# GpSimd takes the squares of x, the key's rotation and one output pair in a two-block transformer kernel

## The chip, the cores and the metric

The kernel runs on one core of one Trainium2 chip. The metric is the device time of one execution in microseconds (us); lower is better. The core's engines, as the profile names them: PE (TensorE, with PEld for its weight loads), DVE (VectorE), ACT (ScalarE), POOL (GpSimd) and SP (SyncE, which issues all DMAs here; SPq is its queue).

## The reference, cut to what matters

A sequence of 256 tokens of width 1024 goes through three transformer layers and a final norm, all in float32. Only the beginning and the end matter here. The beginning, for the input `x`:

```python
h = rms_norm(x, attn_pre_g[0])
a = h @ w_a                                   # 1024 -> 384 + 256 + 64
cq, ckv, kr = split(a, [384, 640])
q  = (rms_norm(cq,  g_q)  @ w_uq)             # 8 heads of 128 plain + 64 rotated
kv = (rms_norm(ckv, g_kv) @ w_ukv)            # 8 heads of 128 key + 128 value
q_rope, k_rope = apply_rope(q[..., 128:], cos, sin), apply_rope(kr, cos, sin)
s = (q_nope @ k_nope.T + q_rope @ k_rope.T) * scale
```

The end: `out = rms_norm(x6, g_final)`, where x6 is the sum after the last feed-forward layer. `rms_norm(x, g)` is x / sqrt(mean(x²) + eps) * g over the 1024 features of a token.

## The kernel before, in words

All activations lie transposed, features on 128 partitions and the 256 tokens along the row, so that x is eight tiles of 128x256. A float32 product is made of three fast ones: each weight and each activation is split into a high part that the fast format holds exactly (made by ACT, a copy that rounds) and a low part (made by DVE, the difference), and PE adds high·high, high·low and low·high. Weights come from memory in pieces of 16 tiles of 128x128 through four raw buffers (`raw`), in the fixed order of `PIECES`. For weight piece w, `hi_part` (ACT, L1017) makes a half of its 16 tiles and `lo_part` (DVE, L1507) a quarter; PE waits for the quarter that it reads. This is named "w4 quarter 2" and the like below. Pieces w0 to w2 hold `w_a`, w3 to w7 the matrices `w_uq` and `w_ukv` ("mla").

The five engines run five programs written out by hand, each in its own fixed order, tied by semaphores. Nothing is reordered at run time: an instruction that waits holds up all that stand behind it on its engine.

The start goes like this. SP asks for x and the first weights in six blocks (L476); block b holds both for one or two of the eight feature tiles. **The lead** (`first_lead`, L568 to L578) makes four output tiles of `h @ w_a` at once: for each feature tile k, PE runs four products with the high parts, four with x's low part (DVE, `x_low`, L1548), four with the weight's low part (DVE, L1507). Between those DVE makes the angles of the rotation (`angle`, L1673 to L1686). Then come the last two tiles of `w_a` (wa 4, and wa 5, which is the key's rotated part), the first tiles of `w_ukv` (wuk) and `w_uq` (wuq), and so on in the order of `_order0`.

The norms are not applied to `h`: the products run on unnormed values, and the factor 1/rms is multiplied in later. Its sum of squares over the features is a product with a matrix of ones. For x: ACT squares four pairs of tiles (`x0_square`, L1137), DVE adds them up (`square_sum`, L1537) and folds the halves (`fold`, L1543), and PE sums over partitions (`sums`, L694). For kv and q, ACT squares the two or three tiles out of PSUM (`bank_squares`, L1147) and PE sums each by a product of its own and adds a share of x's sum for eps (`low_rank_sums`, L720). These sums stand in PE's order before wuq 6. `rms` (ACT, L1045 and L1048) makes the three factors.

The key: ACT copies wa 5 from its PSUM bank to `K` (L1182), SP issues four DMAs that exchange the halves (L485), and DVE multiplies and adds (`key_rope`, L1611 to L1620). The bank counts as free only from the first of these DVE operations (`S.rot_k`, event `("wa", 5)`), and wuq 6 is what takes that bank next. The query's first two tiles go the same way (L1186, L485, `query_rope`, L1637 to L1641). The first attention scores (L750) need all of this.

The end: after the last product DVE adds x6's last tile (L2059), ACT squares it, PE sums, ACT makes the factor (L1045, L1048), DVE multiplies four pairs of tiles by it (L2127), and SP stores each pair (L518) and waits for the last.

Of the kernel before, what the change touches and what calls it, by code (L numbers as in the profile page):

```python
# [13 lines left out]
T = 256  # L14
P = 128
# [302 lines left out]
def build(nc, a):  # L318
    ctx = ExitStack()
    with ctx:  # L320
# [134 lines left out]
        S.rot_k = signal("key_rope_made")  # L455
        S.swap = signal("rope_halves_swapped")
# [3 lines left out]
        S.result = signal("result_made")  # L460

# [10 lines left out]
        def sync_program(e, counted):  # L472
# [43 lines left out]
            for j in range(0, 8, 2):  # L516
                q.wait_ge(S.result, j)
                e.dma_start(a["out"][:, j:j + 2, :], yb[:, j:j + 2, :]).then_inc(S.out_stored.tick(j), 16)  # L518
            q.wait_ge(S.out_stored, 6)
# [3 lines left out]
        def tensor_program(e, counted):  # L523
# [187 lines left out]

            def low_rank_sums(s, b):

                out = take(b, S.act_tmp, ("log", s))
                bank_of["sums", s] = b
                q.wait_ge(S.square, (s, "all"))
                q.wait_ge(S.sqsum, ("x0", "sum"))
                terms = [(ones, src) for src in low_squares[s]] + [(shares[s], sqacc[0][:, 0:T])]
                for i, (fixed, src) in enumerate(terms):
                    m = e.matmul(out[:, 0:T], fixed[:, :], src, start=i == 0, stop=True, skip_group_check=True)  # L720
                m.then_inc(S.sums.tick(s), 1)
# [74 lines left out]
            tiles("wa", 5, 1, 8, hh, hl, "h0", 3, S.rot_k)  # L796
# [7 lines left out]
            for step, i in _order0():  # L804
# [8 lines left out]
                elif step == "wuq":  # L813
                    n, k = i // 3, i % 3
                    if i == 6:
                        sums("x0", 7, acc=1)
                        low_rank_sums("kv", 6)
                        low_rank_sums("q", 5)
                    if n % 2 == 0 and k == 0:
                        bank_of["wuq", n] = (2, 3, 1, 2, 0, 2)[n // 2]  # L820
                        take(bank_of["wuq", n], S.dve_out, ("wuq", n))
                    q.wait_ge(S.xlo, ("cq", 2 + k))
                    product("wuq", i, banks[bank_of["wuq", n - n % 2]][:, (n % 2) * T:(n % 2 + 1) * T], cqh[:, 2:5, :],
                            cql[:, 2:5, :], k, k == 0, k == 2, ("wuq", n - 1) if n % 2 == 1 and k == 2 else None)
                elif step == "wuv":
                    g, k, tb = i // 4, i // 2 % 2, i % 2
                    if i == 0:
                        norm_columns("kv", 7)
                    if k == 0:
                        bank_of["wuv", g, tb] = ((0, 6), (7, 3))[g][tb]  # L830
                        take(bank_of["wuv", g, tb], S.act_out, ("wuv", g, tb))
                    token_block("wuv", g, 2, cqh, cql, k, tb)
                elif step == "wo0":
                    out_chunk("wo0", i, A0.oh, A0.ol, "o0")
                elif step == "scores":
                    q.wait_ge(S.dve_out, ("wuk", 2 * i))
                    q.wait_ge(S.dve_out, ("wuq", (2, 4, 8, 10)[i]))
                    q.wait_ge(S.rot_k, "k")
                    q.wait_ge(S.rot, ("q", i // 2))
                    scores("o0", i, mla_parts(i), (4, 5))  # L840
                elif step == "turn":
                    turn("o0", A0, *i, (5, 6)[i[1]])
                elif step == "values":
                    values("o0", A0, i, P, A0.PT[i % 2], ("wuv", i // 2, 1), S.soft, ("o0", "turned", i, 1), 7)
# [151 lines left out]
        def scalar_program(e, counted):  # L996
# [138 lines left out]
            def x0_square(i):  # L1135
                into = sqacc[0][:, :] if i == 0 else sqv[i]
                e.activation(into.rearrange("p (a b) -> p a b", a=2), x0[:, 2 * i:2 * i + 2, :], ACT.Square).then_inc(  # L1137
                    S.square.tick(("x0", i)), 1)

# [18 lines left out]
            x0_square(0)  # L1158
            x0_square(1)
# [5 lines left out]
            x0_square(2)  # L1165
            q.wait_ge(S.trig, "abs")
            e.activation(cosb, tmp[0][:, :], ACT.Sin, scale=-1.0, bias=epsc[:, 1:2]).then_inc(S.trig.tick("cos"), 1)
            hi_part(3)
# [4 lines left out]
            hi_part(4)  # L1173
# [5 lines left out]
            x0_square(3)  # L1179
            hi_part(4)  # L1180
            q.wait_ge(S.gemm, ("wa", 5))
            e.activation(A0.K[:, 8, :], banks[bank_of["wa", 5]][:, 0:T], ACT.Copy).then_inc(S.rope_raw.tick("key"), 1)  # L1182
            log_tables()
            hi_part(5)
            q.wait_ge(S.gemm, ("wuq", 0))
            e.activation(A0.Q[:, 8:10, :], pair(banks[bank_of["wuq", 0]]), ACT.Copy).then_inc(S.rope_raw.tick("query"), 1)  # L1186
            hi_part(5)
            rms("x0")
            rms("kv")
            rms("q")  # L1190

# [287 lines left out]
            rms("x6")  # L1479
# [3 lines left out]
        def vector_program(e, counted):  # L1483
# [122 lines left out]
            def key_rope():  # L1606

                to = A0.K[:, 8, :]
                q.wait_ge(S.trig, "cos")
                q.wait_ge(S.swap_in["key"], "rows")  # L1610
                e.tensor_tensor(to, to, cosb, ALU.mult).then_inc(S.rot_k.tick("cosines", ("wa", 5)), 1)  # L1611
                e.tensor_tensor(tmp[3][:, :], tmp[3][:, :], sinb, ALU.mult).then_inc(S.rot_k.tick("sines"), 1)
                q.wait_ge(S.rot_k, "sines")
                e.tensor_tensor(to, to, tmp[3][:, :], ALU.add).then_inc(S.rot_k.tick("turned"), 1)

            def key_rope_scaled():
                to = A0.K[:, 8, :]
                q.wait_ge(S.rot_k, "turned")
                q.wait_ge(S.rms, "x0")
                e.tensor_tensor(to, to, Rs[0][:, 0:T], ALU.mult).then_inc(S.rot_k.tick("k"), 1)  # L1620
# [72 lines left out]
            for k in range(8):  # L1693
                x_low(k)
                lo_part(2)
                if k >= 2:
                    angle(k - 2)
            angle(6)
            angle(7)
            square_sum("x0", 1, sqv[1])  # L1700
            lo_part(3)
            lo_part(3)
            square_sum("x0", 2, sqv[2])
            lo_part(3)
            lo_part(3)
# [12 lines left out]
            lo_part(4)  # L1718
            lo_part(4)
# [3 lines left out]
            square_sum("x0", 3, sqv[3])  # L1723
            fold("x0")
            for _ in range(4):
                lo_part(5)
            lo_part(5)
            lo_part(5)
            key_rope()
            key_rope_scaled()  # L1730
            scaled_out("wuk", 0, 2, Rs[1], "kv", lambda m: A0.K[:, m, :])

            for step, i in _order0():
# [7 lines left out]
                elif step == "wuq":  # L1741
                    if i % 2 == 1 and i % 6 != 5 and i > 6:
                        lo_part(_mla_used(step, i) + SPLIT)
                    if i % 6 == 5:
                        n = i // 6 * 2
                        if n == 0:
                            query_tables()
                            scaled_out("wuq", 2, 2, Rs[2], "q", lambda m: A0.Q[:, QCHUNK[m], :])
                        if n in (0, 6):
                            query_rope(n)  # L1750
                        elif n != 2:
                            scaled_out("wuq", n, 2, Rs[2], "q", lambda m: A0.Q[:, QCHUNK[m], :])
                        lo_part(_mla_used(step, i) + SPLIT)
# [370 lines left out]
            twice = Rs[0][:, 0:T].rearrange("p (a b) -> p a b", a=1).broadcast_to([P, 2, T])  # L2124
            for j in range(0, 8, 2):
# [5 lines left out]
        def gpsimd_program(e, counted):  # L2131
# [5 lines left out]
            for s in ("kv", "q"):  # L2137
# [10 lines left out]
                            channel_multiplier=1).then_inc(S.const.tick("ready"), 1)  # L2148
            q.wait_ge(S.relb_in, "relb")
# [19 lines left out]


# [151 lines left out]
```

## Time and profile before

| | |
|---|---|
| median of 3 runs | 961.05 us (961.02 to 961.13) |
| the profiled execution | 960.99 us, span of its trace 959.1 us |
| PE busy | 944.2 us, 98% of the span |
| DVE, ACT, POOL busy | 718.9 us (75%), 543.6 us (57%), 17.8 us (2%) |
| granted TensorE clock | 0.998 on the mean |

The span is from the first to the last instruction in the trace; the execution lasts 1.9 us longer. Busy shares tell which engine sets the pace over the whole kernel. A change at one place has to be read there: in the order of time, on each engine, and in what each idle time ended on.

### The profile page before, as it was taken

To read this page: it belongs to the slowest core of one execution; us is meant where nothing else is said; L and a number is where in the kernel's file an instruction comes from. 1 tells how busy PE (TensorE), PEld (TensorE's weight loads), DVE (VectorE), ACT (ScalarE), POOL (GpSimd) and SP (SyncE) were. 2 spreads that over 40 slices of the span, in tenths; PEclk is the share of its full clock that TensorE was granted. 3 is DMA by queue.
4 is the path that set the end of the run, shared out by engine and by line. 5 is a ranking of instruction groups with operands and counts; after the bars stand their busy time and mean duration, and the time that the engine had idled before them with its cause. 6 is when DMAs were issued, how large, how long until landed. Compare 5 with 4: busy or idle time off the path is not lost.

```text
span 959.1 us, 18737 instructions
## 1 busy us (share of the span) xinstructions
PE 944.2 (98%) x7890; PEld 911.9 (95%) x7890; DVE 718.9 (75%) x1332; ACT 543.6 (57%) x845; POOL 17.8 (2%) x51
## 2 busy tenths in 40 slices
PE   9999999999999999999999999999999999999997
PEld 9989999999998988899999998998999999999996
DVE  7875897787569777799888789655656789888653
ACT  7755654444447366565444554556756576766542
POOL 0000000000000000000000000000320000000000
PEclk9999999999999999999999999999999999999999
DMA  9645487667736734268768892653344636555621
GB/s 341 231 169 206 166 281 249 233 251 270 256 134 220 263 132 139 83 224 314 295 227 290 317 329 75 258 176 133 107 143 147 220 132 220 183 213 179 217 89 44
DMA packets 28259, 195.62 MB, mean 204 GB/s; under 512 B 3216, under 2 KB 3600, under 8 KB 5264
## 3 DMA queue, kind: packets, MB, share of 16 engines
q1 hardware_dynamic: 28176, 194.43, 57.3%
q8 instruction: 62, 1.02, 0.4%
q14 instruction: 21, 0.17, 0.1%
HBM read 192.98 MB, written 1.05 MB: 202 GB/s over the span
## 4 chain that ended last, share of the span: by engine, by line
PE 93%; ACT 3%; DVE 2%; DMA 1%; issue 1%; SPq 0%; POOL 0%; DVEq 0%; ACTq 0%
PE bank L548 26%; PE bank L549 25%; PE bank L554 25%; PE bank L750 2%; PE bank L776 2%; PE bank L592 2%; PE bank L603 2%; PE bank L597 1%; PE bank L760 1%; PE bank L631 1%; PE bank L637 1%; PE bank L632 1%; PE bank L669 1%; PE bank L675 1%; PE bank L670 1%; DMA s_front<-in_front 1%
## 5 line engine op out<-in xcount | busy, mean ns | idle before, releaser
L1507 DVE TENSOR_TENSOR s_wlo<-s_raw,s_whi 128x512 fp32r<-128x512 f32 (+1 forms) x354 | 364.4, 1070 | 121.9 <-ACT s_whi L1017 121.7
L1017 ACT ACTIVATE s_whi<-s_raw 128x1024 fp32r<-128x1024 f32 (+2 forms) x226 | 299.5, 1353 | 193.6 <-PE bank L554 187.3
L548 PE MATMUL bank<-s_hh,s_whi 128*128 128x256 f32 x1392 | 390.2, 280 | 1.3 <-DVE s_wlo L1507 1.0
L549 PE MATMUL bank<-s_hl,s_whi 128*128 128x256 f32 x1392 | 384.8, 276 | 0.0
L554 PE MATMUL bank<-s_hh,s_wlo 128*128 128x256 f32 x1383 | 382.2, 276 | 0.0
L548 PEld LDWEIGHTS bank<-s_hh,s_whi 128*128 128x128 f32 x1392 | 261.4, 188 | 6.6 <-issue 4.2
L549 PEld LDWEIGHTS bank<-s_hl,s_whi 128*128 128x128 f32 x1392 | 261.5, 188 | 0.1
L554 PEld LDWEIGHTS bank<-s_hh,s_wlo 128*128 128x128 f32 x1383 | 259.7, 188 | 0.0
L548 PE MATMUL bank<-s_ph,s_whi 128*128 128x256 f32 x528 | 145.9, 276 | 0.0
L549 PE MATMUL bank<-s_pl,s_whi 128*128 128x256 f32 x528 | 145.7, 276 | 0.0
L554 PE MATMUL bank<-s_ph,s_wlo 128*128 128x256 f32 x525 | 144.9, 276 | 0.0
L549 PEld LDWEIGHTS bank<-s_pl,s_whi 128*128 128x128 f32 x528 | 99.1, 188 | 0.0
L548 PEld LDWEIGHTS bank<-s_ph,s_whi 128*128 128x128 f32 x528 | 99.1, 188 | 0.0
L554 PEld LDWEIGHTS bank<-s_ph,s_wlo 128*128 128x128 f32 x525 | 98.5, 188 | 0.0
L1522 DVE CUSTOM_DVE_ANT_0 s_raw<-s_raw,s_adacc 128x1024 f32<-128x1024 f32 x48 | 56.7, 1218 | 0.0
L548 PE MATMUL bank<-s_oh,s_whi 128*128 128x256 f32 x128 | 36.5, 285 | 0.4 <-DVE s_ol L1589 0.4
L549 PE MATMUL bank<-s_ol,s_whi 128*128 128x256 f32 x128 | 35.5, 277 | 0.0
L554 PE MATMUL bank<-s_oh,s_wlo 128*128 128x256 f32 x126 | 34.9, 277 | 0.0
L1790 DVE TENSOR_TENSOR s_tmp<-bank,s_R 128x256 f32<-128x256 f32 x44 | 18.5, 420 | 20.1 <-PE bank L554 19.0
L592 PE MATMUL bank<-s_hh,s_whi 128*128 128x256 f32 x128 | 31.4, 281 | 2.2 <-ACT s_hh L1230 1.6
L2100 DVE SCALAR_TENSOR_TENSOR s_tmp<-bank,s_cols,s_tmp 128x255 f32<-128x255 f32 (+1 forms) x44 | 21.2, 482 | 16.2 <-ACT s_tmp L1450 15.4
L1061 ACT ACTIVATE s_S<-s_S,s_small 128x128 f32<-128x128 f32 x64 | 28.2, 448 | 4.3 <-DVE s_small L1569 4.3
(274 smaller groups left out, 1288.6 us busy)
## 6 DMA issues: line engine op xcount, KB each, us to landing
s_raw<-in_gu SPq DMA_DIRECT2D x44, 1024.0 KB, 5.0
s_raw<-in_dn SPq DMA_DIRECT2D x33, 1024.0 KB, 4.9
s_raw<-in_wada SPq DMA_DIRECT2D x24, 1024.0 KB, 5.2
s_raw<-in_up SPq DMA_DIRECT2D x22, 1024.0 KB, 4.9
s_raw<-in_wo SPq DMA_DIRECT2D x8, 1024.0 KB, 4.9
s_raw<-in_win_g SPq DMA_DIRECT2D x8, 1024.0 KB, 4.9
s_raw<-in_mla SPq DMA_DIRECT2D x4, 1024.0 KB, 13.9
s_raw<-in_wkv_v SPq DMA_DIRECT2D x4, 1024.0 KB, 5.7
```

What stands on the lines that cost most here:

```text
L548: e.matmul(out, hi, xh[:, k, :], start=first, stop=False, skip_group_check=True)
L549: e.matmul(out, hi, xl[:, k, :], start=False, stop=False, skip_group_check=True)
L554: m = e.matmul(out, lo, xh[:, k, :], start=False, stop=last, skip_group_check=True)
L592: e.matmul(out, hi, xh[:, k, :], start=k == 0 and j % 2 == 0, stop=False, skip_group_check=True)
L603: last = e.matmul(out, hi, xl[:, k, :], start=False, stop=k == nk - 1, skip_group_check=True)
L750: m = e.matmul(pair_banks[a][:, cols_], x[:, blk * P:(blk + 1) * P], y[:, 0:rows], start=i == 0 and blk == 0, stop=last, skip_group_check= ...
L776: m = e.matmul(out, v, probs[:, a, keys], start=first, stop=kb == 1, skip_group_check=True)
L1017: e.activation(whi[w % SPLIT][:, at], src, ACT.Copy).then_inc(S.hi.tick((w, c0)), 1)
L1061: m = e.activation(sc[:, at], sc[:, at], ACT.Exp, scale=scale, bias=w[:, 4 + i:5 + i], accum_out=w[:, 8 + i:9 + i])
L1507: e.tensor_tensor(wlo[s][:, at], src, whi[s][:, at].bitcast(F32), ALU.subtract).then_inc(S.lo.tick((i, j), (i, "all")), 1)
L1522: m = e.tensor_tensor_reduce(out=src, in0=src, in1=cact[:, :], scale=1.0, scalar=0.0, op0=ALU.mult, op1=ALU.add, accum_out=modv[:, j:j + 1])
L2100: e.scalar_tensor_tensor(out=v[:, shift:T], in0=bank[:, 0:T - shift], scalar=col(name, n), in1=v[:, shift:T], op0=ALU.mult, op1=ALU.add)
```

## The change

GpSimd now squares the four pairs of x, adds them and folds the sum (signal `x0_sum`); it later rotates the key, and it multiplies one of the four output pairs at the end. DVE adds up the squares of kv and of q (`low_squares_added`), so that PE needs two products for each of these sums where it needed three and four, and one of ACT's instructions, the copy of the key, is now what frees the bank of wa 5. The orders of ACT and DVE at the start are changed, the query's rotation on DVE now stands ahead of two quarters of w4, and the factor for the last pairs is written twice: to PSUM for DVE, then to SBUF for GpSimd.

```diff
             def low_rank_sums(s, b):
-                terms = [(ones, src) for src in low_squares[s]] + [(shares[s], sqacc[0][:, 0:T])]
-                for i, (fixed, src) in enumerate(terms):
-                    m = e.matmul(out[:, 0:T], fixed[:, :], src, start=i == 0, stop=True, skip_group_check=True)
+                q.wait_ge(S.x0_sum, "sum")
+                e.matmul(out[:, 0:T], shares[s][:, :], sqacc[0][:, 0:T], start=True, stop=True, skip_group_check=True)
+                q.wait_ge(S.sqsum, (s, "low"))
+                e.matmul(out[:, 0:T], ones[:, :], low_squares[s][0], start=False, stop=True, skip_group_check=True).then_inc(
...
-            tiles("wa", 5, 1, 8, hh, hl, "h0", 3, S.rot_k)
+            tiles("wa", 5, 1, 8, hh, hl, "h0", 3, S.rope_raw)
...
                     if i == 6:
-                        sums("x0", 7, acc=1)
                         low_rank_sums("kv", 6)
+                        x0_sums(7)
                         low_rank_sums("q", 5)
...
-            x0_square(0)
-            x0_square(1)
+            hi_part(3)
             hi_part(3)
...
-            x0_square(2)
             q.wait_ge(S.trig, "abs")
             e.activation(cosb, tmp[0][:, :], ACT.Sin, scale=-1.0, bias=epsc[:, 1:2]).then_inc(S.trig.tick("cos"), 1)
-            hi_part(3)
+            hi_part(4)
...
-            hi_part(4)
             bank_squares(2, yb[:, 0:2, :])
...
-            x0_square(3)
             hi_part(4)
             q.wait_ge(S.gemm, ("wa", 5))
-            e.activation(A0.K[:, 8, :], banks[bank_of["wa", 5]][:, 0:T], ACT.Copy).then_inc(S.rope_raw.tick("key"), 1)
+            e.activation(A0.K[:, 8, :], banks[bank_of["wa", 5]][:, 0:T], ACT.Copy).then_inc(S.rope_raw.tick("key", ("wa", 5)), 1)
+            hi_part(5)
             log_tables()
-            hi_part(5)
...
-            hi_part(5)
-            rms("x0")
             rms("kv")
             rms("q")
+            rms("x0")
+            hi_part(5)
...
-            rms("x6")
+            e.activation(banks[7][:, 0:T], logs[:, 0:T], ACT.Exp, scale=-0.5).then_inc(S.rms.tick("x6"), 1)
+            e.activation(Rs[0][:, 0:T], logs[:, 0:T], ACT.Exp, scale=-0.5).then_inc(S.rms.tick("x6 again"), 1)
...
+                e.tensor_tensor(terms[0], terms[0], terms[i], ALU.add).then_inc(S.sqsum.tick((s, "low")), 1)
...
+            lo_part(3)
             angle(6)
             angle(7)
-            square_sum("x0", 1, sqv[1])
-            lo_part(3)
-            lo_part(3)
-            square_sum("x0", 2, sqv[2])
-            lo_part(3)
-            lo_part(3)
+            for _ in range(3):
+                lo_part(3)
+            lo_part(4)
+            lo_part(4)
...
-            lo_part(4)
-            lo_part(4)
+            low_squares_added("kv", 1)
             low_rank_low(2, 2)
             low_rank_low(3, 2, True)
             low_rank_low(4, 4, True)
-            square_sum("x0", 3, sqv[3])
-            fold("x0")
-            for _ in range(4):
-                lo_part(5)
+            low_squares_added("q", 1)
+            lo_part(4)
+            low_squares_added("q", 2)
+            lo_part(4)
             lo_part(5)
             lo_part(5)
-            key_rope()
-            key_rope_scaled()
...
                             query_tables()
+                            query_rope(0)
+                            lo_part(5)
+                            lo_part(5)
                             scaled_out("wuq", 2, 2, Rs[2], "q", lambda m: A0.Q[:, QCHUNK[m], :])
...
-            twice = Rs[0][:, 0:T].rearrange("p (a b) -> p a b", a=1).broadcast_to([P, 2, T])
-            for j in range(0, 8, 2):
+            twice = banks[7][:, 0:T].rearrange("p (a b) -> p a b", a=1).broadcast_to([P, 2, T])
+            for j in (0, 2, 6):
...
+            for i in range(4):
+                q.wait_ge(S.first_in[BLOCK_OF[2 * i]], BLOCK_OF[2 * i])
+                q.wait_ge(S.first_in[BLOCK_OF[2 * i + 1]], BLOCK_OF[2 * i + 1])
+                e.tensor_tensor(to.rearrange("p (a b) -> p a b", a=2), x_, x_, ALU.mult).then_inc(
+                    S.x0_sum.tick(("square", i)), 1)
+                if i > 0:
+                    q.wait_ge(S.x0_sum, ("square", i))
+                    e.tensor_tensor(acc[:, :], acc[:, :], sqv[i], ALU.add).then_inc(S.x0_sum.tick(("added", i)), 1)
+            e.tensor_tensor(acc[:, 0:T], acc[:, 0:T], acc[:, T:2 * T], ALU.add).then_inc(S.x0_sum.tick("sum"), 1)
+            e.tensor_tensor(key, key, cosb, ALU.mult).then_inc(S.rot_k.tick("cosines"), 1)
+            e.tensor_tensor(tmp[3][:, :], tmp[3][:, :], sinb, ALU.mult).then_inc(S.rot_k.tick("sines"), 1)
+            e.tensor_tensor(key, key, tmp[3][:, :], ALU.add).then_inc(S.rot_k.tick("turned"), 1)
+            q.wait_ge(S.rms, "x0")
+            e.tensor_tensor(key, key, Rs[0][:, 0:T], ALU.mult).then_inc(S.rot_k.tick("k"), 1)
...
+            q.wait_ge(S.rms, "x6 again")
+            e.tensor_tensor(yb[:, 4:6, :], xT[:, 4:6, :], Rs[0][:, 0:T].rearrange("p (a b) -> p a b", a=1).broadcast_to([P, 2, T]),
+                            ALU.mult).then_inc(S.pool_result.tick(4), 1)
...
-            for j in range(0, 8, 2):
-                q.wait_ge(S.result, j)
+            for j in (0, 2, 6, 4):
+                q.wait_ge(S.pool_result if j == 4 else S.result, j)
```

## Rows read from the trace of the kernel before

**Rows 1.** The page: busy time of PE and DVE, share of the span, instructions.
```profile
PE 944.2 (98%) x7890; PEld 911.9 (95%) x7890; DVE 718.9 (75%) x1332; ACT 543.6 (57%) x845; POOL 17.8 (2%) x51
```

**Rows 2.** Windows of the start: length, busy us (instructions) per engine, PEclk, DMA share, GB/s.
```profile
6.00:17.20 11.20, 11.20 (x99) 11.05 (x97) 10.35 (x24) 8.89 (x18) 0.00 (x0) 1.00 1.02 410
```

**Rows 3.** Timeline of PE: start, us, line, op, out<-in, count, idle before and releaser.
```profile
16.65 0.62 PE L578 MATMUL bank<-s_hh,s_wlo 128*128 128x256 f32 x4
18.27 0.39 PE L548 MATMUL bank<-s_hh,s_whi 128*128 128x256 f32 x1 [1.01 <-DVE s_wlo L1507]
...
27.56 0.60 PE L694 MATMUL bank<-s_sqacc,s_ones 128*128 128x256 f32 x2
...
31.02 0.38 PE L548 MATMUL bank<-s_cqh,s_whi 128*128 128x256 f32 x1
...
37.27 2.33 PE L750 MATMUL bank<-s_K,s_Q 128*128 128x128 f32 x16
```

**Rows 4.** What PE's weight loads waited for, 0 to 60 us: total, times, longest.
```profile
PEld bank L548 <- DVE s_K L1611: 0.2, 1, 0.2
```

**Rows 5.** Timeline of DVE at the start.
```profile
15.21 0.68 DVE L1507 TENSOR_TENSOR s_wlo<-s_front,s_whi 128x512 fp32r<-128x512 f32 x1
15.81 0.88 DVE L1683 SCALAR_TENSOR_TENSOR s_tmp<-s_tmp 128x256 f32<-128x256 f32 x2
...
16.93 0.68 DVE L1537 TENSOR_TENSOR s_sqacc<-s_sqacc,s_V 128x512 f32<-128x512 f32 x1
17.53 1.28 DVE L1507 TENSOR_TENSOR s_wlo<-s_raw,s_whi 128x512 fp32r<-128x512 f32 x2
...
34.31 0.68 DVE L1637 TENSOR_TENSOR s_Q<-s_Q,s_tmp 128x512 f32<-128x512 f32 x1
```

**Rows 6.** Timeline of ACT at the start.
```profile
14.14 0.62 ACT L1137 ACTIVATE s_sqacc<-s_front 128x512 f32<-128x512 f32 x1
...
15.18 1.05 ACT L1017 ACTIVATE s_whi<-s_raw 128x1024 fp32r<-128x1024 f32 x1
...
27.77 0.60 ACT L1186 ACTIVATE s_Q<-bank 128x512 f32<-128x512 f32 x1
```

**Rows 7.** Timeline of POOL: alone, and beside DVE.
```profile
383.19 2.09 POOL L2152 TENSOR_SCALAR_AFFINE_SELECT s_bias<-s_bias 128x2048 f32<-128x2048 f32 x1 [290.98 <-DMA s_bias<-in_relm]
...
677.71 0.29 POOL L2156 TENSOR_SCALAR_AFFINE_SELECT s_PT<-s_PT 128x128 f32<-128x128 f32 x1
...
682.73 0.74 POOL L2158 TENSOR_SCALAR_AFFINE_SELECT s_S<-s_S 128x128 f32<-128x128 f32 x1
```

**Rows 8.** Timeline of DVE in the same stretches.
```profile
382.93 0.28 DVE L1581 TENSOR_SCALAR s_S<-s_S,s_small 128x128 f32<-128x128 f32 x1
383.39 1.97 DVE L1581 TENSOR_SCALAR s_S<-s_S,s_small 128x128 f32<-128x128 f32 x1
...
681.93 0.68 DVE L1507 TENSOR_TENSOR s_wlo<-s_raw,s_whi 128x512 fp32r<-128x512 f32 x1
682.53 0.78 DVE L1507 TENSOR_TENSOR s_wlo<-s_raw,s_whi 128x512 fp32r<-128x512 f32 x1
```

**Rows 9.** Timeline of SP: the exchange of halves, the weight piece between, the first store.
```profile
25.51 2.48 SPq L485 DMA_DIRECT2D s_tmp<-s_K  x4
28.04 1.31 SPq L502 DMA_DIRECT2D s_raw<-in_mla  x1
29.39 2.41 SPq L485 DMA_DIRECT2D s_tmp<-s_Q  x4
...
954.61 0.35 SPq L518 DMA_DIRECT2D out<-s_yb  x1
```

**Rows 10.** DMA issues, 0 to 60 us: KB each, median us to landing.
```profile
s_tmp<-s_Q SPq DMA_DIRECT2D x4, 64.0 KB, 2.2
```

**Rows 11.** DMA share, 954 to 959.12 us, in 40 slices of 0.128 us.
```profile
DMA  0000000000049998999999999999999881000000
```

**Rows 12.** Timeline of DVE at the end.
```profile
953.89 2.50 DVE L2127 TENSOR_TENSOR s_yb<-s_xT,s_R 128x512 f32<-128x512 f32 x4 [2.19 <-ACT s_R L1048]
```

## What was predicted before the change was run

> **What bounds the kernel now.** The page comes first: PE is busy for 944.2 us, 98% of the span [rows 1], so time can be won only where PE waits or computes less, and lost wherever PE is made to wait. The change touches two places, the first 40 us and the last 8, and I read both in the timelines.
>
> At the start, PE goes through the lead without idling: 11.20 us busy in the 11.20 us from 6.0 to 17.2 [rows 2]. The reader should see that DVE is nearly as full: 10.35 of the same 11.20 us, so 0.85 us free. And it runs only just ahead. For the last feature tile, PE starts its products with the weight's low part at 16.65 [rows 3]; DVE made that part from 15.21, and its next instruction starts at 15.81, 0.60 later [rows 5]. So the slack there is about 16.65 - 15.89 = 0.76 us, if the part is done at the recorded end (0.68 after its start). Right behind the lead stands PE's only longer wait, 1.01 us before 18.27, on the first quarter of w2 [rows 3]: ACT squares x first (from 14.14) and makes w2's high part only from 15.18 [rows 6], and DVE adds squares at 16.93 and makes the quarter at 17.53 [rows 5]. From there PE runs on; the eight sum products stand from 27.56 to 31.02 [rows 3], and the first product behind them finds its bank held 0.2 us longer by the key's rotation on DVE [rows 4].
>
> **The change part by part.**
>
> *Fewer sum products.* Eight become five. The eight take 31.02 - 27.56 = 3.46 us, 0.43 each [rows 3], all on PE's path: -1.3 us. Without the edit to the bank that gain would stop at DVE's rotation [rows 4]; with ACT's copy as the release it doesn't. The three additions on DVE that replace the products (128x256, half of a 128x512 one of 0.68 us [rows 5] and some overhead, so about 0.4 each) stand well before PE needs them and cost nothing by themselves; if that cover went, 1.2 us.
>
> *The squares leave ACT and DVE.* ACT loses four squares, 0.52 each by the starts 14.14 and the next but one at 15.18 [rows 6]; DVE loses three additions and the fold. By itself that removes the wait before 18.27: -1.0 us. The key's rotation leaves DVE too; DVE waits for the norm factors there, so that is worth nothing on PE's path.
>
> *The squares come to GpSimd.* This is the term that decides. GpSimd gets seven two-input instructions of 128x512 and one of 128x256, from the landing of the second block on, that is, inside the lead. No row shows such an instruction. But the rows show what GpSimd does to DVE when both read SBUF. GpSimd's 128x2048 pass from 383.19, 2.09 us long [rows 7], stops a 128x128 DVE instruction that takes 0.28 alone: 1.97, so 1.69 us longer [rows 8], or 0.82 ns per element. The 128x128 pass takes 0.29 alone and 0.74 beside DVE's low part [rows 7]; DVE's low part, two inputs in SBUF, takes 0.78 in place of 0.68 [rows 8], again 0.1 us for 128 elements. So they exclude each other: GpSimd waits for the DVE instruction under way, and then DVE waits while GpSimd reads. The same 0.8 ns holds for two very different sizes, so I scale by elements read. Everything that DVE does in the lead reads two SBUF inputs or is of the stopped kind.
>
> The price of one 128x512 instruction of two inputs: 512 elements twice, 2 x 512 x 0.82 = 0.84 us of DVE, if both inputs come through one after the other. The bounds are one pass, 0.42 us (or 0 if GpSimd always gave way, against rows 8), and 1.04 us, if not the reading but the whole instruction stops DVE (2.09 / 4 x 2). I take 0.84: it is nearest to what the rows measure, reading time, and there are two things to read. In all 7.5 x 0.84 = 6.3 us. DVE's idle time takes up 0.85 and its lead over PE 0.76, so the lead ends 6.3 - 1.6 = 4.7 us later. All of it falls in the lead: alternating with DVE instructions of 0.4 to 0.6 us, eight instructions from about 6 us on last to 17 or 18.
>
> Of these instructions the Trainium skill, GPSIMD Engine Reference, section 3.1, gives 4497 ns for 2048 elements, so an estimate of 1.12 us for 512; the sum by it would be 7.5 x 1.12 - 1.6 = 6.8 in place of 4.7, and the end near 966.7. The skill's SBUF — State Buffer, section "Who interferes with whom", says that a DVE instruction with two SBUF inputs and a GpSimd one that reads SBUF exclude each other for the whole instruction. That speaks against this change; rows 7 and 8 agree on the exclusion, but show 0.1 us of DVE lost to a pass of 0.29 us.
>
> Behind the late lead, DVE has two instructions ahead of PE's next need, a step of the angle and w2's first quarter (0.45 and 0.60 [rows 5]), while PE has one group of 0.45 us left: a wait of some 0.5 us in place of 1.01. So the gain of 1.0 shrinks to -0.6 (rounded up for the cold first product of 0.39 us in rows 3).
>
> *Query rotation ahead of two quarters of w4.* A moved step with a DMA behind it. DVE's rotation of the query waits for four DMAs that SP issues after ACT's copy; behind it now stand w4's quarters 2 and 3. From the end of wuq's first pair (27.56 in rows 3): copy done 0.7 later (27.77 plus 0.49 to 0.60 [rows 6]), the fourth issue starts 1.8 after that (2.41 for four [rows 9]), landing 2.2 later [rows 10], rotation 2.0 (three instructions like the one at 34.31, 0.68 [rows 5]), a quarter 0.6: 7.3 us. PE needs quarter 2 after five sum products (2.15) and 14 of the 18 tile products that stand between the sums and the first scores (37.27 - 31.02 = 6.25, 0.35 each [rows 3]: 4.9), so after 7.05. The wait is 0.3, plus up to 1.3 if the weight piece that SP issues between the two exchanges (1.31 [rows 9]) falls in between. I take +0.8. ACT's second half of w4 moves behind the three factors; by the same count it is ready before DVE asks for it.
>
> *The key on GpSimd.* Four instructions of half the size, 4 x 0.42 = 1.7 us of exclusion, while DVE waits for the factors; nothing, up to 0.8 if they meet DVE's quarters. PE needs the key at the first scores (37.27 [rows 3]), several us later.
>
> *The last pair.* DVE's four multiplications take 2.50 us [rows 12]; with three they would end 0.6 earlier. But the stores run back to back: the DMA share stands at 8 or 9 tenths from slice 11 to slice 33, from about 955.4 to 958.3 [rows 11]. The first store's issue, 954.61 [rows 9], starts this stream and doesn't move, and the stream is longer than DVE's work. So 0, at best -0.25 for an earlier last store. DVE now reads the factor from PSUM, so it has one SBUF input and doesn't meet GpSimd.
>
> *Sum*: +4.7 - 0.6 - 1.3 + 0.8 + 0 = +3.6 us. Nothing later gives slack back, since PE is at 98% [rows 1]. On the profiled execution's own time of 960.99 (its span and 1.9 around it, which I leave as they are) that is 964.6; that execution is within 0.1 of the median, so 964.6 stands for both.
>
> **The rivals.**
>
> *No exclusion that matters (the other side).* If GpSimd gave way, or read its inputs so fast that DVE's instructions hide it, the lead stays. Then -1.0 - 1.3 + 0.8 = -1.5: 959.5; with the weight piece out of the way and the last store earlier, -2.5: 958.5. For it: DVE has 1.6 us to spare in the lead. Against it: the 1.97 and the 0.78 in rows 8. The point from which it decides: 7.5 h = 1.6 + 0.6 + 1.3 - 0.8, so h = 0.36 us per 128x512 instruction.
>
> *One pass only.* If two reads cost like one, h = 0.42: 7.5 x 0.42 - 1.6 = 1.6; 1.6 - 0.6 - 1.3 + 0.8 = +0.5: 961.5, no change that can be measured.
>
> *A longer hold.* At 1.04: 7.8 - 1.6 = 6.2, sum +5.1: 966.1. (The granted clock is 1.00 in the lead [rows 2]; that it falls when PE waits there is left out of the range.)
>
> *The change doesn't do what it says* at the end: the last pair brings nothing in any of these cases, as the stores set the end.
>
> **How the numbers follow.** Two reads' worth of exclusion 0.42 (964.6), longer holds 0.18 (966.1 and more), one pass 0.15 (961.5), none 0.25 (958.5 to 959.5). A measurement here tells about 0.2% from no change, 1.9 us. Slower takes the first two, 0.60; same takes one pass and 0.10 of the last; faster 0.15. The range reaches from 958.9, inside the last case, to 967.0 above the longer hold; about 0.07 is left out below and 0.10 above. The likeliest case alone spans 963.0 to 966.0.
>
> **What would show it.** Right: in the lead, PE idles several times on `hl` and `wlo` from DVE, GpSimd's instructions and DVE's alternate without overlap, and the product at 18.27 starts near 22; the sums take 2.2 us. Wrong: DVE's instructions in the lead keep 0.48 and 0.68 us beside GpSimd's. The tail is right if the stores still take 2.7 us from the first. What would make the total wrong is the hold per GpSimd instruction above all: each 0.1 us in it moves the end by 0.75.

## The result: 0.64% slower, and the profile after

| | before | after |
|---|---|---|
| median | 961.04 us (961.02 to 961.13) | 967.20 us (966.64 to 967.78) |
| profiled execution, its span | 960.99, 959.1 us | 967.78, 966.1 us |

The ratio is 1.0064, 95% interval 1.0049 to 1.0079: 6.2 us slower. The prediction said 964.6 and 958.9 to 967.0; the direction was right, the size was not, and the time lies 0.2 us above the range. (The profiled execution, on which the rows below rest, is 0.6 us above the median.)

The page's first part: PE is as full as before [rows 1], and POOL has 32.5 us in place of 17.8. This hardly shows where the time went.

```profile
PE 946.9 (98%) x7884; PEld 913.4 (95%) x7884; DVE 723.7 (75%) x1326; ACT 542.1 (56%) x842; POOL 32.5 (3%) x64
```

What PE waited for between 5 and 50 us (in all, times, longest; `s_hl` is x's low part, `s_whi` and `s_wlo` a weight's high and low part) does. Before, the same list has one line, the 1.01 us ahead of w2 [rows 3].

```profile
PE bank L575 <- DVE s_hl L1553: 2.3, 2, 1.3
PE bank L550 <- DVE s_wlo L1512: 1.6, 1, 1.6
PE bank L580 <- DVE s_wlo L1512: 1.3, 2, 1.0
PE bank L570 <- ACT s_whi L1026: 0.2, 1, 0.2
```

The first and third lines are in the lead, the second is a wait for w4's quarter at 42.41. PE's timeline (start, us, line, tiles, count, idle before and releaser):

```profile
12.93 0.74 PE L575 MATMUL bank<-s_hl,s_whi 128*128 128x256 f32 x4 [1.29 <-DVE s_hl L1553]
14.62 0.74 PE L580 MATMUL bank<-s_hh,s_wlo 128*128 128x256 f32 x4 [0.95 <-DVE s_wlo L1512]
15.20 0.92 PE L570 MATMUL bank<-s_hh,s_whi 128*128 128x256 f32 x4
17.14 1.22 PE L575 MATMUL bank<-s_hl,s_whi 128*128 128x256 f32 x4 [1.03 <-DVE s_hl L1553]
18.28 1.23 PE L580 MATMUL bank<-s_hh,s_wlo 128*128 128x256 f32 x4
...
21.01 1.05 PE L580 MATMUL bank<-s_hh,s_wlo 128*128 128x256 f32 x4
21.86 0.78 PE L570 MATMUL bank<-s_hh,s_whi 128*128 128x256 f32 x4
...
24.30 0.62 PE L580 MATMUL bank<-s_hh,s_wlo 128*128 128x256 f32 x4
24.75 0.28 PE L550 MATMUL bank<-s_hh,s_whi 128*128 128x256 f32 x1
...
33.60 0.59 PE L727 MATMUL bank<-s_sqacc,s_adacc 128*128 128x256 f32 x2
...
35.56 0.47 PE L550 MATMUL bank<-s_cqh,s_whi 128*128 128x256 f32 x1
...
42.41 0.38 PE L550 MATMUL bank<-s_cqh,s_whi 128*128 128x256 f32 x1 [1.55 <-DVE s_wlo L1512]
...
43.90 2.33 PE L759 MATMUL bank<-s_K,s_Q 128*128 128x128 f32 x16
```

Read the starts. Up to 15.20 PE waits again and again. From 17.14 to 21.86 it waits no more, but four products take 0.85 to 1.14 us instead of 0.45 (22.94 to 23.39 and on). The windows of the same stretches (length, busy us of PE, PEld, DVE, ACT and POOL, granted clock as a share of 2.4 GHz, DMA share, GB/s) say why:

```profile
6.00:17.20 11.20, 7.51 (x53) 6.62 (x53) 11.20 (x12) 8.81 (x16) 9.35 (x8) 0.92 1.02 413
17.20:21.86 4.66, 4.66 (x20) 4.45 (x21) 4.66 (x10) 0.00 (x0) 0.47 (x1) 0.50 0.95 399
21.86:24.75 2.89, 2.89 (x25) 2.89 (x25) 2.86 (x8) 1.13 (x3) 0.00 (x0) 0.95 0.02 6
```

The granted clock, 1.00 before [rows 2], stands at 0.50, the 1.2 GHz level, after a stretch in which PE waited three times for about a microsecond. DVE is full, 11.20 of 11.20 us. Its timeline beside GpSimd's:

```profile
8.86 1.53 DVE L1512 TENSOR_TENSOR s_wlo<-s_front,s_whi 128x512 fp32r<-128x512 f32 x1
10.31 1.38 DVE L1670 CAST s_tmp<-s_xT 128x256 f32<-128x256 int32 x1
11.62 1.26 DVE L1553 SCALAR_TENSOR_TENSOR s_hl<-s_front,s_hh 128x256 fp32r<-128x256 f32 x1
12.80 1.77 DVE L1512 TENSOR_TENSOR s_wlo<-s_front,s_whi 128x512 fp32r<-128x512 f32 x1
...
21.27 0.68 DVE L1512 TENSOR_TENSOR s_wlo<-s_front,s_whi 128x512 fp32r<-128x512 f32 x1
```

```profile
5.96 1.04 POOL L2151 TENSOR_TENSOR s_sqacc<-s_front 128x512 f32<-128x512 f32 x1 [3.11 <-DMA s_front<-in_front]
8.54 1.31 POOL L2151 TENSOR_TENSOR s_V<-s_front 128x512 f32<-128x512 f32 x1 [1.53 <-DMA s_front<-in_front]
9.92 1.62 POOL L2155 TENSOR_TENSOR s_sqacc<-s_sqacc,s_V 128x512 f32<-128x512 f32 x1
11.50 1.09 POOL L2151 TENSOR_TENSOR s_V<-s_front 128x512 f32<-128x512 f32 x1
12.67 1.34 POOL L2155 TENSOR_TENSOR s_sqacc<-s_sqacc,s_V 128x512 f32<-128x512 f32 x1
```

Each of GpSimd's eight instructions stops the DVE instruction that follows it. Against the 0.68, 0.47, 0.35 and 0.29 us that the same DVE instructions take where nothing stops them, the four squares cost 0.87, 0.85, 0.79 and 0.78 us, the three additions 1.09, 1.09 and 1.08, and the fold 0.53: 7.08 us in all. DVE's last part for the lead, the row at 21.27, is done at 21.95; before, at 15.89 [rows 5].

At the end (GpSimd's pair, the stores, and the DMA share between 956 and 966.1 us in 40 slices of 0.25 us; rows 9, 11 and 12 are those of before):

```profile
960.84 1.88 DVE L2123 TENSOR_TENSOR s_yb<-s_xT,bank 128x512 f32<-128x512 f32 x3 [2.17 <-ACT bank L1483]
```

```profile
961.56 2.04 SPq L520 DMA_DIRECT2D out<-s_yb  x4
```

```profile
DMA  0000000000000000000000000599999999992000
```

DVE's work there is 0.62 us shorter, yet the stores still run back to back for 2.6 us, and the first one's issue comes 6.95 us later than before (954.61 [rows 9]), the end of the span 7.0 later.

### The profile page after: what moved, and what is told of

It reads as the page before. It is cut to its first block, busy times and chain, and to the rows that moved or that the text cites. A ratio compares the mean times of both kernels' runs of the same rounds, so it can differ in the third digit from the quotient of the medians.

```text
span 966.1 us, 18731 instructions
## 1 busy us (share of the span) xinstructions
PE 946.9 (98%) x7884; PEld 913.4 (95%) x7884; DVE 723.7 (75%) x1326; ACT 542.1 (56%) x842; POOL 32.5 (3%) x64
## 3 DMA queue, kind: packets, MB, share of 16 engines
HBM read 192.98 MB, written 1.05 MB: 201 GB/s over the span
## 4 chain that ended last, share of the span: by engine, by line
PE 92%; ACT 3%; DVE 2%; issue 1%; DMA 1%; SPq 0%; POOL 0%; DVEq 0%; ACTq 0%
PE bank L550 25%; PE bank L551 25%; PE bank L556 25%; PE bank L759 2%; PE bank L785 2%; PE bank L594 2%; PE bank L605 2%; PE bank L599 1%; PE bank L769 1%; PE bank L633 1%; PE bank L639 1%; PE bank L634 1%; PE bank L671 1%; PE bank L677 1%; PE bank L672 1%
```

## The experiments

Each kernel is the changed one with the edit shown, unless another is named; ratios are to the kernel before, 95% intervals in brackets.

**Squares of x back on ScalarE and VectorE.** The rest of the change stays.

```diff
+            x0_square(0); x0_square(1)          # ACT, behind both halves of w2
...
-                e.tensor_tensor(to.rearrange("p (a b) -> p a b", a=2), x_, x_, ALU.mult).then_inc(   # GpSimd, and its sums
...
+            x0_added(1); x0_added(2)            # DVE, behind w2's quarters
```

> The changed kernel with the squares and the sum of x taken off GpSimd: ACT squares them (behind both halves of w2), DVE adds them; the rest of the change stays. Theory (GpSimd shuts DVE out of SBUF in the lead, and PE's clock falls in the waits): the lead ends at about 17.1 us as before the change, the granted clock is 1.00 throughout, the wait before w2 and three sum products are saved, w4 still comes late by 1 to 1.5 us: 958.5 to 960.0. Rival (the new orders of ACT and DVE cost the time, GpSimd is harmless): 966 to 967.5.

Measured: 961.67 us (961.24 to 963.79), 1.0009 [1.0000, 1.0018], that is, 5.5 less than with GpSimd's squares. The granted clock is 1.00 in all windows from 6 to 40 us. So GpSimd's squares carry the loss and the rival falls. But the theory missed by some 2 us, and PE's waits and DVE's timeline show them:

```profile
PE bank L550 <- DVE s_wlo L1521: 2.3, 1, 2.3
```

```profile
33.24 0.69 DVE L1653 TENSOR_TENSOR s_Q<-s_Q,s_tmp 128x512 f32<-128x512 f32 x1 [1.49 <-DMA s_tmp<-s_Q]
33.85 1.22 DVE L1654 TENSOR_TENSOR s_tmp<-s_tmp 128x512 f32<-128x512 f32 x1
35.17 0.69 DVE L1657 TENSOR_TENSOR s_Q<-s_Q,s_tmp 128x512 f32<-128x512 f32 x1
35.78 1.29 DVE L1521 TENSOR_TENSOR s_wlo<-s_raw,s_whi 128x512 fp32r<-128x512 f32 x2
```

DVE idles 1.49 us for the exchanged halves with two quarters of w4 behind it, and PE waits 2.3 us for the first of them. The 1.22 is one of GpSimd's key instructions, 0.54 on top of 0.68.

**w4's quarters ahead of the rotation.**

```diff
+            hi_part(5)                          # ACT: ahead of the three factors
             rms("kv")
...
-            lo_part(5); lo_part(5)              # DVE: two quarters ...
+            for _ in range(4): lo_part(5)       # ... all four, ahead of the rotation
...
                             query_rope(0)
-                            lo_part(5); lo_part(5)
```

> The changed kernel with one step of its order undone: ACT makes w4's second half ahead of the three factors, and DVE makes all four quarters of w4 ahead of the query's rotation. Theory (the 1.55 us that PE waits for w4 at 42.4 us is lost to that order alone): the wait goes and 1.3 to 1.6 us come off, 965.4 to 966.0 beside the changed kernel's 967.2. Rival (the wait only moves to the first scores, which need the rotation): 966.8 to 967.5.

Measured: 965.86 (965.08 to 967.20), 1.0044 [1.0027, 1.0061]; by the medians 1.3 us less than the changed kernel, whose own times (966.64 to 967.78) overlap with these. The wait for w4 is gone, and a smaller one stands at the scores instead:

```profile
43.38 2.43 PE L759 MATMUL bank<-s_K,s_Q 128*128 128x128 f32 x16 [0.61 <-DVE s_Q L1605]
```

**The clock: idle products in PE's waits**, a first try.

```diff
+                    for _ in range({3: 10, 4: 8}.get(k, 0)):   # ahead of x's low part; {3: 8, 4: 4} ahead of the weight's
+                        e.matmul(banks[7][:, 0:P], ones[:, :], ones[:, :], start=True, stop=True, skip_group_check=True)
                     q.wait_ge(S.xlo, (made, k))
```

> The changed kernel with 18 and 12 idle products (ones times ones, 128 columns, into an unused bank) put into PE's waits at the fourth and fifth feature tile of the lead, so that PE is kept at work while DVE is shut out. Theory (part of the loss is the granted clock, which fell to half from about 15 to 22 us): the clock stays at 1.00, products of the last three feature tiles take 0.45 us a group in place of 0.85 to 1.1, the lead ends near 22.5 in place of 24.75: 964.8 to 965.5. Rival (DVE alone sets the end of the lead): 967 or, if the idle products run over, up to 968.

Measured: 967.24, 1.0059 [1.0044, 1.0074], well above the theory's span and in the rival's. The clock held (1.00 from 17.20 to 21.86), yet nothing was won, and the run doesn't decide between the two: there were too many idle products. They ran for 2.15 us where PE had waited 1.29, and for 1.70 and 0.81 us at 18.09 and 20.35, so that PE itself was late and the lead ended at 25.79.

**The same with fewer idle products**, no longer than the waits.

```diff
-                    for _ in range({3: 10, 4: 8}.get(k, 0)):
+                    for _ in range({3: 5, 4: 5}.get(k, 0)):
...
-                    for _ in range({3: 8, 4: 4}.get(k, 0)):
+                    for _ in range({3: 4, 4: 2}.get(k, 0)):
```

> The changed kernel with idle TensorE products into a free bank only where TensorE waits in the lead: 5 ahead of the third products and 4 ahead of the fourth group for feature tile 3, 5 and 2 for tile 4 (0.21 us each, somewhat less than the waits of 1.29, 0.95, 1.03). Theory: after these waits the granted clock falls and the groups of four products take 0.85 to 1.1 us in place of 0.455; with the clock held, TensorE stays right behind VectorE, whose last part for the lead is done at 21.95, so the lead ends near 22.8 to 23.2 in place of 24.75 and the kernel at 965.3 to 965.8. Rival: VectorE alone sets the end of the lead, or the clock falls all the same: 966.6 to 967.8, with the end of the lead at 24.5 or later.

Measured: 965.26, 1.0043 [1.0031, 1.0056], 1.9 us less than the changed kernel and at the lower edge of the expected span. Windows and PE's timeline:

```profile
17.20:22.53 5.33, 5.20 (x40) 4.80 (x40) 5.33 (x13) 0.00 (x0) 0.66 (x1) 1.00 0.84 349
```

```profile
21.91 0.62 PE L584 MATMUL bank<-s_hh,s_wlo 128*128 128x256 f32 x4
22.53 0.38 PE L550 MATMUL bank<-s_hh,s_whi 128*128 128x256 f32 x1
```

At 1.00 the lead is over at 22.53 instead of 24.75, 2.2 us earlier. Of these, 0.4 can be DVE's own: in this execution its last part for the lead is done at 21.54, in the changed kernel's at 21.95. So 1.8 to 2.2 us of the lateness were the low clock, and the rest, 5.3 to 5.7 us against 17.26 before, is DVE's.

**One input for GpSimd.** The squares become max(x, 0) + 1, the additions copies.

```diff
-                e.tensor_tensor(to.rearrange("p (a b) -> p a b", a=2), x_, x_, ALU.mult)
+                e.tensor_scalar(to.rearrange("p (a b) -> p a b", a=2), x_, 0.0, 1.0, ALU.max, ALU.add)
...
-                    e.tensor_tensor(acc[:, :], acc[:, :], sqv[i], ALU.add)
+                    e.tensor_copy(acc[:, :], sqv[i])
```

> The changed kernel with GpSimd's two-input instructions for x replaced by instructions of one input and the same size (a maximum with zero for the squares, a copy for the additions; the fold stays), so that the sum of x is left out. Theory (DVE is shut out for as long as GpSimd reads, 0.82 ns per element and input): DVE's shut-out instructions are 0.4 to 0.5 us longer each in place of 0.8 to 1.1, the lead ends near 19 us without a fall of the clock, 960 to 962. Rival (a fixed hold per GpSimd instruction, whatever it reads): 966 to 967.5.

Measured: 962.57 (962.10 to 964.45), 1.0016 [1.0006, 1.0025], 0.6 above the expected span; PE's waits have one of 2.2 us for w4 in them, as with the squares back. The profiled execution is the longest of them, 964.45: behind that wait its granted clock is 0.58 from 38.90 to 43.00, and the 16 score products at 38.91 take 3.94 us in place of 2.33 [rows 3]. In the lead the clock is 1.00. The timelines of GpSimd and of DVE:

```profile
11.22 2.09 POOL L2151 TENSOR_SCALAR s_V<-s_front 128x512 f32<-128x512 f32 x1
13.38 0.85 POOL L2155 COPY s_sqacc<-s_V 128x512 f32<-128x512 f32 x1
```

```profile
11.46 1.09 DVE L1512 TENSOR_TENSOR s_wlo<-s_front,s_whi 128x512 fp32r<-128x512 f32 x1
13.68 0.70 DVE L1677 TENSOR_SCALAR s_tmp<-s_tmp 128x256 f32<-128x256 f32 x1
```

An instruction of GpSimd that lasts 2.09 us and one that lasts 0.85 both stop DVE for 0.41 us (1.09 against 0.68, 0.70 against 0.29). It is not GpSimd's duration that counts, but what it reads: 512 elements of one tensor cost 0.41 (0.35 at the least in this lead), and the squares, two reads of one tensor, 0.82 on the mean.

**The additions read one tensor twice.**

```diff
-                    e.tensor_tensor(acc[:, :], acc[:, :], sqv[i], ALU.add)
+                    e.tensor_tensor(acc[:, :], sqv[i], sqv[i], ALU.add)
```

> The changed kernel with GpSimd's three additions reading one tensor twice (the new square and itself) in place of the running sum and the new square; the sum of x's squares is then not that of x. Theory: GpSimd's additions stop VectorE for 1.08 us in the lead and its squares for 0.83, because the additions read two tensors and the squares one tensor twice; the additions would then stop VectorE for 0.83 too, and VectorE would end its lead some 0.75 earlier than 21.95. Rival: it is the operation or the in-place output that costs 0.25 more: the additions keep 1.05 to 1.1.

Beside the second addition DVE's low part takes

```profile
12.17 1.52 DVE L1512 TENSOR_TENSOR s_wlo<-s_front,s_whi 128x512 fp32r<-128x512 f32 x1
```

in place of 1.77: the three additions now stop DVE for 0.84, 0.84 and 0.86 us. Two different tensors, one of them also the output, hold longer than one tensor twice. (Which of these two differences matters, the run doesn't tell: it changed both.) DVE ends its lead at 20.87, 1.08 us earlier; the three additions account for 0.72 of that. The time of the one run was 966.16.

**GpSimd's squares behind the lead.**

```diff
             acc = sqacc[0]
+            q.wait_ge(S.xlo, ("h0", 7))         # GpSimd, ahead of its first square
```

> The changed kernel with GpSimd's squares and sums of x held back until VectorE has made the last low part of x, at the end of the lead. Theory: the cost is that GpSimd's reading takes VectorE's time, wherever it stands; the lead then ends at 17.1 to 17.3 at the full granted clock, but some 7 us of stops fall on VectorE between 17 and 28, where it makes the next weight parts with little time to spare, and the sum of squares is ready only near 27.5 to 28.5, so that TensorE waits there instead: 963 to 966. Rival: only the lead is so tight, and behind it the stops are hidden: 961.2 to 962.0, as with the squares on ScalarE and VectorE.

Measured: 964.88, 1.0039 [1.0026, 1.0053], inside the theory's span and well outside the rival's. The lead runs as before, clock 1.00 from 6 to 24 us, but PE's waits come behind it, not for the sum of squares, as expected, but for DVE's low parts; and there the clock falls (the window is read like those above):

```profile
PE bank L550 <- DVE s_cql L1707: 1.9, 1, 1.9
PE bank L550 <- DVE s_wlo L1512: 1.6, 2, 0.8
```

```profile
24.00:40.00 16.00, 13.32 (x90) 12.66 (x89) 13.81 (x23) 10.65 (x16) 7.87 (x8) 0.89 0.34 108
```

DVE's five quarters from 18.36 take 7.83 us, where five that nothing stops take 3.09. After the wait of 1.9 us, from 26.64 to 29.98, the granted clock is 0.51 and PE's products follow each other at 0.21 us in place of 0.11 to 0.12; that is some 1.5 us of this kernel's loss. The place changes the price (2.3 us less than in the lead), not the sign.

**Squares back and w4 first**, the first two edits together.

> The changed kernel with both edits of two earlier runs: the squares of x made again by ScalarE and added by VectorE, and w4's last two quarters (with ScalarE's second half of w4 ahead of the three norm factors) ahead of the query's rotation. Theory: with the squares back 2.3 us of wait on a quarter of w4 was left; in that run VectorE idled 1.49 us for the exchanged halves from 31.75, and two quarters take 1.29, so they fit there and the rotation starts where it did, 33.2, and ends near 35.9; the first scores would come at 37.99 - 2.3 = 35.7 and wait 0.2 to 0.8 for the query. The end: 961.67 - 2.3 + 0.5 = 959.9 (959.3 to 960.4), that is, below the kernel before. Rival: the wait only moves to the scores or to another quarter, and the time stays at 961.4 to 961.9.

Measured: 960.35 (959.92 to 960.46), 0.9991 [0.9983, 1.0000]. Better than the squares alone by 1.3, at the upper edge of the expected span: PE waits no more for w4, but 1.05 us at the scores, for the scaling of the query's pair that DVE makes behind the rotation.

```profile
36.41 2.43 PE L759 MATMUL bank<-s_K,s_Q 128*128 128x128 f32 x16 [1.05 <-DVE s_Q L1614]
```

**Only the sums and the bank**: that kernel, with key and last pair back on DVE as well.

```diff
+            key_rope()                          # DVE, ahead of the key's scaling
             scaled_out("wuk", 0, 2, Rs[1], "kv", lambda m: A0.K[:, m, :])
...
-            for j in (0, 2, 6):
+            for j in range(0, 8, 2):            # all four output pairs on DVE
```

> Only the shortened sums and the bank's early release (with ScalarE's and VectorE's weight parts in the order of the changed kernel, the two w4 quarters ahead of the rotations); the squares of x on ScalarE and VectorE, the key's rotation on VectorE and the last pair on VectorE, as in the kernel before. Theory: five sum products in place of eight give 1.3 to 1.5 us; the key's rotation on GpSimd and the last pair are worth nothing on TensorE's path, so this ends where the kernel with GpSimd's key and last pair ends, 959.3 to 960.4. Rival: the key's rotation on VectorE holds up the query's rotation or the quarters of w4, and the time is 0.5 to 1.5 us above that kernel's.

Measured: 960.55, 0.9994 [0.9985, 1.0003]. 0.2 above the kernel with GpSimd's key and pair, less than the two can be told apart by: these two parts of the change are worth nothing that shows. It is 0.5 below the kernel before, though the wait ahead of w2 (1.0) is gone and the sums take 2.1 us in place of 3.46: 1.1 of that goes into a wait of PE at the scores for the scaling of the query's pair, the rest is not assigned.

**Only the last pair**, on the kernel before.

```diff
-            for j in range(0, 8, 2):            # DVE
+            for j in (0, 2, 6):                 # DVE; GpSimd multiplies pair 4, stored last
```

> The kernel before with only the end changed: the third pair of result chunks on GpSimd, stored last, and the norm factor written twice by ScalarE (into a bank for VectorE, into SBUF for GpSimd). Theory: the stores run back to back from the first one's issue and set the end, so VectorE's shorter work is worth nothing: 960.8 to 961.3, the DMA row full between the first and the last store. Rival: VectorE's four multiplications set the end, and with three of them it comes 0.4 to 0.6 us earlier: 960.4 to 960.6. Or the pair that is stored last is late on GpSimd, and it comes 0.3 or more later.

Measured: 961.15, 1.0001 [0.9992, 1.0010]. DVE's three multiplications take 1.88 us, as in the changed kernel, and the end stays: the stores set it.

**The pair's scaling ahead of the rotation**, on the kernel with the squares back and w4 first.

```diff
+                            scaled_out("wuq", 2, 2, Rs[2], "q", lambda m: A0.Q[:, QCHUNK[m], :])
                             query_rope(0)
-                            scaled_out("wuq", 2, 2, Rs[2], "q", lambda m: A0.Q[:, QCHUNK[m], :])
```

> The kernel with the squares back on ScalarE and VectorE and w4's quarters first, and with one more exchange on VectorE: the scaling of the query's pair (0.75 us) ahead of the query's rotation instead of behind it. There TensorE waited 1.05 us at the first scores for that scaling, while VectorE idled 0.76 us for the exchanged halves ahead of the rotation. Theory: the scaling fits into that idle time, the scores wait 0.3 to 0.4 us, and the end comes 0.6 to 0.7 earlier than 960.35: 959.6 to 959.9. Rival: the pair's bank is not ready by then, or the rotation itself sets the scores: 960.2 to 960.6.

Measured: 959.64 (959.17 to 960.08), 0.9985 [0.9977, 0.9994]: the fastest kernel here, 1.4 us below the one before. The scaling fits where DVE had idled, of which 0.17 us are left, and PE's wait at the scores is 0.33:

```profile
32.51 0.74 DVE L1614 TENSOR_TENSOR s_Q<-bank,s_R 128x256 f32<-128x256 f32 x2
33.42 1.14 DVE L1653 TENSOR_TENSOR s_Q<-s_Q,s_tmp 128x512 f32<-128x512 f32 x1 [0.17 <-DMA s_tmp<-s_Q]
```

## Why the prediction was right in sign and wrong in size

The places on PE's path, each as the difference of starts in the profiled executions:

| step | predicted | measured |
|---|---|---|
| the lead's end, before 18.27 - 1.01 = 17.26 [rows 3] | +4.7 | 24.75: +7.5 |
| the wait ahead of w2 | -0.6 | -1.0, it is gone |
| first w2 product to sums: 8.85 us, before 9.29 | 0 | -0.44 |
| sums: 1.96 us, before 3.46 | -1.3 | -1.5 |
| behind the sums to the scores: 8.34 us, before 6.25 | +0.8 | +2.1 |
| the rest, and the last pair | 0 | +0.3, and 0 |
| sum | +3.6 | +7.0 (span) |

**The squares on GpSimd: the mechanism was right, the term too small.** GpSimd's reading does exclude DVE's instructions, and the prediction's case of two reads at 0.84 each is what the squares cost (0.82 on the mean). One-input instructions at 0.41 confirm the scaling by elements read that was taken from [rows 7, 8]. But the step "in all 7.5 x 0.84 = 6.3 us" took all instructions as equal, and the three additions hold 1.09 each, so the sum was 7.08; less the 1.6 of slack that is 5.5. DVE's part of the lead came 6.06 later, and from this alone, by the run with few idle products, the lead ends 5.3 to 5.7 later, not 4.7. (In that run the product at 18.27 starts at 22.53; the prediction had it "near 22".)

The Trainium skill, GPSIMD Engine Reference, section 3.1, led to an estimate of 1.12 us for one such instruction and an end near 966.7. The trace agrees on the duration (1.04 us for the first square, the shortest). The end by it is nearer to 967.2 than the prediction's, but that sum too was made without the low clock; the stops themselves, 7.08 us, lie between 6.3 and 7.5 x 1.12 = 8.4. The Trainium skill, SBUF — State Buffer, section "SBUF: two separate sides", has such instructions exclude each other for the whole instruction. Here the measurement differs and decides: GpSimd's 2.09 us with one input stopped DVE for 0.41.

**The step that failed is the one in brackets under the longer hold**: "that it falls when PE waits there is left out of the range". It fell, to the 1.2 GHz level (0.50 from 17.20 to 21.86), and cost 1.8 to 2.2 us of the lead and 1.9 of the time. That is the largest part of the miss: the sum had this term at nothing. The waits that bring it about were in the forecast themselves ("PE idles several times"), so the two should not have been kept apart.

**The query's rotation** was mis-sized too: +0.8 against a wait of 1.55 us ahead of w4's quarter and +2.1 over the whole segment. The count of the path from the copy to the quarter, 7.3 us, had the fourth DMA issue start 1.8 behind the copy; the four took 3.17 us in all (2.41 before [rows 9]), and one GpSimd key instruction stopped the rotation, 1.24 in place of 0.68. The prediction had priced the key at 0 because DVE waits meanwhile, with "up to 0.8 if they meet DVE's quarters"; they met the rotation. w4 first gave back 1.3 of this, in the changed kernel and with the squares back. By the starts the wait is 1.7 us (40.58 to 42.41 in place of 0.12). The other 0.4 of the segment's +2.1 and the -0.44 ahead of the sums are mostly pace: single products follow each other by 0.118 us in some stretches and by 0.113 in others, in both kernels; no run was made on that, and the cause stays open.

**The sums, the bank and the last pair** came out as worked out on PE's path: five products took 1.96 us, and the tail was worth nothing, alone as well as in the change. In the whole time the sums and the bank show only 0.5 us, within the noise. That the wait ahead of w2 would shrink only by 0.6 was too careful: PE was so late that w2's first quarter was there.

## What to carry to other kernels

Work given to GpSimd is not free for DVE where DVE is nearly full and PE follows it closely: count every tensor that GpSimd reads, at 0.4 us per 512 float32 elements here and more with two different tensors, as if DVE did the work. Where a forecast makes PE wait several times in a row, price the fall of its clock with it: the products after the waits took about twice as long for 4.7 us here. And before a step that waits for a DMA is moved, put on its engine ahead of it whatever is needed next and is ready: two such exchanges won 2.0 us here, and the squares left on ScalarE and VectorE gave the fastest kernel.

## What was not expected of the hardware

GpSimd's hold on DVE depends on what it reads: at 512 elements 0.41 us for one input, and with two inputs in one and the same kind of instruction 0.82 for one tensor read twice and 1.09 for two tensors, one of them also the output. The hold doesn't follow GpSimd's own duration: an instruction of 2.09 us cost DVE 0.41, one of 1.04 us cost it 0.87. DVE's instructions with a single SBUF input, the cast at 10.31 (1.38 in place of 0.29) and the angle's steps, were stopped as fully as those with two; but at the end, where DVE's second input came from PSUM, three instructions beside GpSimd's pair took 1.88 us, no more each than the four before. A wait's length alone doesn't tell whether the clock falls: besides the lead with its three waits of about 1 us, it fell behind one of 1.9 us (squares behind the lead) and one of 2.2 (one input), and not behind one of 1.55 (the changed kernel, at 42.41) or of 2.3 (squares back). And 30 idle products cost as much as they won, where 16 of them (0.21 us each) gave back 1.9 us.
